# Channel-major rows and norms summed strip by strip in a hybrid decoder step on one core

### What is the reference?

```python
def rmsnorm(x, g):
    xf = x.astype(jnp.float32)
    xf = xf * lax.rsqrt(jnp.mean(xf * xf, axis=-1, keepdims=True) + EPS)
    return (xf * g.astype(jnp.float32)).astype(x.dtype)
...
    for i in range(DEPTH):
        mod = cs @ ada_w[i] + ada_b[i]
        sh1, sc1, g1, sh2, sc2, g2 = jnp.split(mod, N_ADA, axis=-1)
        h = rmsnorm(x, norm_mix_g[i]) * (1.0 + sc1[:, None]) + sh1[:, None]
        ...
        x = x + g1[:, None] * out
        h = rmsnorm(x, norm_ffn_g[i]) * (1.0 + sc2[:, None]) + sh2[:, None]
        x = x + g2[:, None] * swiglu(h, ffn_w_in[i], ffn_w_out[i])
    return rmsnorm(x, final_norm_g), jnp.stack(new_ret), jnp.stack(new_pool)
```

### What does the change do?

The host now hands over x, the conditioning vectors, gains, biases and the pooling history with channels first, and turns the outputs back itself, so the transposes, the copies behind them and the staging of rows are gone. ACT squares each strip of two chunks as soon as its residual is done (`square`), in the lap ahead of the norm, and DVE adds the strip to a running sum (`add_squares`); the splits ahead move between the residuals (`close_out`). PE sums once, six columns (`norm`). Then h is made chunk by chunk: DVE multiplies a chunk's prompt columns by gate and root at once (`prompt`), ACT adds the shift while it rounds, DVE makes the remainder (`low`), and PE waits for each chunk in the first half of a block. Sample columns: DVE multiplies all by the root and finishes the first four chunks, POOL finishes the other twelve (`samples_of`). POOL also places and copies the pooling history. The final norm is one operation a chunk, stored two chunks at a time.

```diff
+        sq = [silu_g[:, 2 * i:2 * i + 2, :] for i in range(2)]
+        sq_sum = v_tok[:, :, :].rearrange("p t d -> p (t d)")[:, 0:2 * T].rearrange("p (c t) -> p c t", c=2)
...
+            def samples_of(n, mod, shift):
+
+                pool.wait_ge(n_xr_s, n + 1)
+                for q in range(1, 4):
+                    t = (u_s[:, 4 * q:4 * q + 4, :, HIST:] if n == 2 else
+                         scratch[:, 4 * q:4 * q + 4, TP:T].rearrange("p c (b t) -> p c b t", b=NS))
+                    then(nc.gpsimd.tensor_tensor(t, t, by_token(gate_pool, 4 * q), ALU.mult))
+                    settle()
+                    nc.gpsimd.tensor_tensor(t, t, by_token(mod, shift + 4 * q), ALU.add).then_inc(n_smp_pool, 1)
...
+            act.dma_start(csT[:, :, :], a["c"]).then_inc(c_in, 16)
             act.dma_start(table[:, :], a["table"]).then_inc(const_in, 16)
-            act.dma_start(c_rows[0:1, :], a["c_prompt"]).then_inc(c_in, 16)
-            act.dma_start(c_rows[1:NC9, :], a["c_sample"]).then_inc(c_in, 16)
...
-            act.wait_ge(c_in, 32)
-            A(c_rows[0:NC9, :], c_rows[0:NC9, :], ACT.Silu).then_inc(c_silu, 1)
+            act.dma_start(ada_bT[:, :], a["ada_b"]).then_inc(rows_in, 16)
+            act.dma_start(gains[:, :], a["gains"]).then_inc(rows_in, 16)
+            act.wait_ge(c_in, 16)
+            A(csT[:, :, :], csT[:, :, :], ACT.Silu).then_inc(cs_ready, 1)
+            for q in range(4):
+                act.dma_start(X[:, 4 * q:4 * q + 4, :], a["x"][:, 4 * q:4 * q + 4, :]).then_inc(x_in, 16)
...
+            def square(n, s):
+
+                if n == 0:
+                    act.wait_ge(x_in, 16 * 4)
+                else:
+                    act.wait_ge(pair_free[s % 2], x_freed[n] + s // 2 + 1)
+                freed = 7 * n if s < 2 else 7 * n + max(1, s - 2)
+                if freed:
+                    act.wait_ge(n_part, freed)
+                A(sq[s % 2], X[:, 2 * s:2 * s + 2, :], ACT.Square).then_inc(n_sq, 1)
...
+                        if c == 2 or (q and c % 4 == 0):
+                            if q:
+                                act.wait_ge(n_smp_pool, 3 * n + q)
+                            else:
+                                act.wait_ge(n_smp, n + 1)
+                            A(h_hi[:, 4 * q:4 * q + 4, TP:T], scratch[:, 4 * q:4 * q + 4, TP:T], ACT.Copy).then_inc(n_hi_s, 1)
+                        A(h_hi[:, c, 0:TP], scratch[:, c, 0:TP], ACT.Identity, bias=bias).then_inc(n_hi, 1)
...
+            for s in range(8):
+                square(0, s)
...
+            def add_squares(n, s):
+
+                if s == 0:
+                    return
+                dve.wait_ge(n_sq, 8 * n + s + 1)
+                if s > 1:
+                    dve.wait_ge(n_part, 7 * n + s - 1)
+                V.tensor_tensor(sq_sum, sq[0] if s == 1 else sq_sum, sq[s % 2], ALU.add).then_inc(n_part, 1)
...
+                if ahead is not None:
+                    split(ahead)
+                dve.wait_ge(n_rstd, n + 1)
+                V.tensor_tensor(diag[:, :, :], ident.unsqueeze(1).broadcast_to([P, 3, P]),
+                                rstd[:, 0:3].unsqueeze(2).broadcast_to([P, 3, P]), ALU.mult).then_inc(n_diag, 1)
...
+                def prompt(c):
+                    t = u_p[:, c, HIST:] if n == 2 else scratch[:, c, 0:TP]
+                    V.scalar_tensor_tensor(t, X[:, c, 0:TP], gate_pool[:, c, 0:1], rb[:, 0:TP], ALU.mult, ALU.mult)\
+                        .then_inc(n_xr, 1)
...
+                    dve.wait_ge(n_hi, DC * rounded + c + 1)
+                    V.scalar_tensor_tensor(h_lo[:, c, 0:TP], scratch[:, c, 0:TP], mod[:, shift + c, 0:1],
+                                           h_hi[:, c, 0:TP].bitcast(F32), ALU.add, ALU.subtract).then_inc(h_ready, 1)
...
+                t = token_rows(0, 4)
+                then(times_root(0, 4))
+                prompt(0)
+                settle()
+                then(V.tensor_tensor(t, t, by_token(gate_pool, 0, 4), ALU.mult))
+                prompt(1)
+                settle()
+                V.tensor_tensor(t, t, by_token(mod, shift, 4), ALU.add).then_inc(n_smp, 1)
+                times_root(4, 12).then_inc(n_xr_s, 1)
+                prompt(2)
+                for c in range(3, DC):
+                    prompt(c)
+                    low(c - 3)
+                for c in range(DC - 3, DC):
+                    low(c)
...
+            def close_out(gate, chunk, n, first, ada=None):
+
+                for s in range(3 if first == 5 else 1, first):
+                    add_squares(n, s)
+                ahead = 0
+                for s in range(first, 8):
+                    if ada is not None:
+                        split(ada)
+                        ahead += 1
+                    residual(s, gate, chunk, s - 7 - ahead)
+                    if s < 7:
+                        add_squares(n, s)
+                add_squares(n, 7)
...
+            for c in range(DC):
+                ins = V.scalar_tensor_tensor(scratch[:, c, :], X[:, c, :], gains[:, GAIN_FINAL + c:GAIN_FINAL + c + 1],
+                                             rb, ALU.mult, ALU.mult)
+                if c % 2:
+                    ins.then_inc(y_scaled, 1)
...
+                        if fresh is not None and m == 0:
+                            pe_.wait_ge(h_ready, fresh + c + 1)
...
+                pe_.wait_ge(n_part, 7 * n + 7)
+                if n == 0:
+                    pe_.wait_ge(mod_dve, ADA0)
+                for t, rows in enumerate((P, P, NS * TS)):
+                    for half in range(2):
+                        ins = MM(mbank[0][0:rows, t:t + 1], sq_sum[:, half, P * t:P * t + rows], ones[:, 0:1],
+                                 start=half == 0, stop=half == 1)
...
```

433 lines of the change are left out of this document (164 added, 269 removed).

### What does the profiler show before the change?

The page is one execution under the profiler, slowest core; times in us unless marked ns, Lnnn a source line. Parts: engine busy times, 40 slices in busy tenths (PEclk is TensorE's granted clock), DMA queues, the critical chain, the costliest instruction groups (busy, mean ns, idle before and its releaser), DMA issues.

```text
span 3636.1 us, 62159 instructions
## 1 busy us (share of the span) xinstructions
PE 3414.2 (94%) x23769; PEld 3082.3 (85%) x23769; DVE 1759.4 (48%) x2693; ACT 1099.3 (30%) x1364; POOL 95.0 (3%) x149
## 2 busy tenths in 40 slices
PE   6699999999999986999999999998589999999997
PEld 2488888888888876899999999997479999999997
DVE  0333554635547357344444444445844444555555
ACT  0232332222322223323222222232333333333333
POOL 0000000000000000000000000000200000000000
PEclk6699999999999997999999999998799999999998
DMA  8665667576675644666666666664154444444442
GB/s 280 215 227 206 236 215 244 191 251 210 215 252 208 246 174 150 242 210 211 215 209 212 214 209 212 214 221 150 47 197 146 149 150 150 148 147 149 150 150 75
DMA packets 192401, 699.48 MB, mean 192 GB/s; under 512 B 21117, under 2 KB 21437, under 8 KB 191945
## 3 DMA queue, kind: packets, MB, share of 16 engines
q1 hardware_dynamic: 170816, 619.26, 50.2%
q0 software_dynamic: 20512, 74.97, 6.2%
q10 hardware_dynamic: 946, 3.37, 0.3%
HBM read 656.04 MB, written 41.48 MB: 192 GB/s over the span
## 4 chain that ended last, share of the span: by engine, by line
PE 87%; DVE 5%; DMA 4%; issue 2%; ACT 1%; SPq 0%; POOL 0%; ACTq 0%; DVEq 0%; POOLq 0%
PE pair L1153 26%; PE pair L1155 25%; PE pair L1154 24%; PE adab L1168 5%; DMA sb_raw<-in_ada_w 2%; DMA sb_raw<-in_ret_w_in 2%; DVE sb_silu_g L792 1%; DVE sb_w_lo L749 1%; PE m L1141 1%; PE m L1340 1%; DVE sb_big L1001 1%; PE m L1306 1%; PE pair L1141 1%; PE m L1182 0%; PE m L1336 0%
## 5 line engine op out<-in xcount | busy, mean ns | idle before, releaser
L749 DVE TENSOR_TENSOR sb_w_lo<-sb_raw,sb_w_hi 128x1024 fp32r<-128x1024 f32 x792 | 965.3, 1223 | 1375.4 <-ACT sb_w_hi L516 1372.4
L516 ACT ACTIVATE sb_w_hi<-sb_raw 128x1024 fp32r<-128x1024 f32 x792 | 837.7, 1060 | 2050.3 <-PE pair L1155 1009.0
L1153 PE MATMUL pair<-sb_h_hi,sb_w_hi 128*128 128x320 f32 x4416 | 1405.2, 318 | 36.5 <-DVE sb_h_lo L831 19.5
L1155 PE MATMUL pair<-sb_h_hi,sb_w_lo 128*128 128x320 f32 x4416 | 1369.9, 310 | 0.0
L1154 PE MATMUL pair<-sb_h_lo,sb_w_hi 128*128 128x320 f32 x4416 | 1369.4, 310 | 0.0
L1153 PEld LDWEIGHTS pair<-sb_h_hi,sb_w_hi 128*128 128x128 f32 x4416 | 835.1, 189 | 152.0 <-issue 105.1
L1154 PEld LDWEIGHTS pair<-sb_h_lo,sb_w_hi 128*128 128x128 f32 x4416 | 835.9, 189 | 0.0
L1155 PEld LDWEIGHTS pair<-sb_h_hi,sb_w_lo 128*128 128x128 f32 x4416 | 834.6, 189 | 0.0
L1153 PE MATMUL pair<-sb_y_hi,sb_w_hi 128*128 128x320 f32 x1920 | 600.9, 313 | 11.1 <-DVE sb_y_lo L989 10.6
L1154 PE MATMUL pair<-sb_y_lo,sb_w_hi 128*128 128x320 f32 x1920 | 595.2, 310 | 0.0
L1155 PE MATMUL pair<-sb_y_hi,sb_w_lo 128*128 128x320 f32 x1920 | 595.0, 310 | 0.0
(11 more groups left out here) (171 smaller groups left out, 1453.4 us busy)
## 6 DMA issues: line engine op xcount, KB each, us to landing
sb_raw<-in_ada_w SPq DMA_DIRECT2D x384, 512.0 KB, 3.6
sb_raw<-in_ffn_w_in SPq DMA_DIRECT2D x352, 512.0 KB, 3.6
sb_raw<-in_ret_w_in SPq DMA_DIRECT2D x192, 512.0 KB, 4.9
sb_raw<-in_ffn_w_out SPq DMA_DIRECT2D x176, 512.0 KB, 3.6
sb_big<-in_state_ret POOLq DMA_DIRECT2D x32, 1024.0 KB, 9.5
sb_raw<-in_ret_w_out SPq DMA_DIRECT2D x64, 512.0 KB, 4.0
out_state_ret_sample<-sb_big POOLq DMA_DIRECT2D x32, 1024.0 KB, 6.5
out_state_ret_prompt<-sb_o_s POOLq DMA_DIRECT2D x8, 512.0 KB, 5.0
```

The source lines that it names most:

```text
L516: A(w_hi[s][:, :, :], raw[C.n["unit"] % RAW_SLOTS][:, :, :], ACT.Copy).then_inc(hi_done, 1)
L749: V.tensor_tensor(w_lo[s][:, :, :], raw[slot][:, :, :], w_hi[s][:, :, :].bitcast(F32), ALU.subtract)\
L1153: MM(out, wh, hi[:, c, :], start=first and k == 0, stop=False)
L1155: ins = MM(out, wl, hi[:, c, :], start=False, stop=last and k == BK - 1)
```

### How fast was the old version?

| | |
|---|---|
| median of 3 runs | 3634.56 us (3632.96 to 3636.08) |
| profiled execution | 3637.65 us, span of its instructions 3636.1 us |
| PE busy, share of the span | 3414.2 us, 94% |
| DVE | 1759.4 us, 48% |
| ACT | 1099.3 us, 30% |
| POOL | 95.0 us, 3% |
| DMA traffic | 699.48 MB, 192 GB/s over the span |

### What happened to the run time?

Run time went down by 1.7%.

| | before | changed |
|---|---|---|
| median of 4 runs | 3635.32 us (3632.96 to 3639.52) | 3574.40 us (3567.99 to 3576.35) |
| profiled execution | 3637.65 us | 3572.51 us |
| span of its instructions | 3636.1 us | 3570.9 us |

The changed kernel takes 0.9828 of the time, 95% interval 0.9811 to 0.9845: 61 us less. The forecast was 3578, the range 3566 to 3605. The last two columns are the time of one event in both traces; a part is what their distance grows by. The last conditioning copy is ACT's copy for the last of the sixteen strips ("last copy" from here on), a first product is DVE's first multiplication of X by the root in a norm, and a closing lap is the output lap ahead of a norm.

A forecast was written before the change was run, and what follows sets the result against it. Only the joints count (start, five norms, end), bound by an engine chain mostly awaiting DVE, at the start by the weight stream. Nine terms sum to -58.0: 3579.7 against the profiled time, 3576.6 against the median; forecast 3578, range 3566 to 3605.

The forecast's parts named there:

- Start: Opening of the kernel: without PE's turns of x the weight stream runs on; -7.5 us (bounds -4 to -9).
- Norm 0: First norm: squares and sums move into the conditioning loop, leaving the fourth weight block late; -7.6 us (-6 to -9).
- Norm 1: Second norm: squares and additions run in the lap before, then one set of column sums; -4.5 us (-3 to -6).
- Norm 2 and pooling: Third norm and pooling: shorter chain, faster chunks, no waits for turned history; together -15 us (-9 to -17).
- Norm 3: Fourth norm: additions partly fill DVE's idle time before the seventh residual; first product earlier, -6.2 us (-4 to -8).
- the end: Final norm and output: short sums, one product a chunk, stores alongside, no transposes; -14.2 us (-11 to -16).
- Making h: Behind norms 0, 1 and 3: chunks feed PE one by one; -1 us for each norm (-2 to +5).
- 1: POOL's sample columns: elementwise operations are slow, the 58 us gain is gone at 3.9 us each; chance 0.04.
- 2: Norms 0 to 3: POOL and DVE delay each other, POOL's time is lost to DVE; +23 us, 3601; chance 0.11.
- 3: First blocks behind norms: PE's clock stays low when fed by chunks; +9.3 us in three norms, 3606; chance 0.08.
- 4: Start does not shorten: x lands late, squares hold the copies, fourth block late; +12 us, 3590; chance 0.12.
- Its signs of being wrong: POOL rows over 2 us, h remainders over 0.48, clock 0.5 through first blocks, PE waiting inside laps before norms 1, 2, last.

The follow-up runs named there:

- runs 5: Changed kernel with DVE's fourth remainder of weights moved from before the diagonal to behind it; 0.9802 of the kernel before, 3566.6 us.
- 9: Changed kernel with the fourth remainder behind the diagonal and, in closing laps, each residual ahead of the remainder of weights; 0.9790 of the kernel before, 3557.1 us.

### Why was the prediction right, and where it was off?

Its mechanism was right and five of its nine parts came within 1.3 us, but that the total came within 4 us is in part luck: what the start gained beyond its term made up for what norms 1 to 3 fell short by.

**The bound.** It held that the joints are bound by a chain in which DVE is the one awaited: runs 5 and 9 shorten DVE's chain alone, and the time falls by as much or more (7.8 and 17.3 us in the medians, for 5.9 and some 14 at the joints).

**Start, -14.0 for -7.5.** The mechanism was right, and the term mis-sized: "14 us at 120 instead of 319 GB/s leaves 8.7 us of transfer undone". It left out that the first strip starts 7.1 us earlier (8.90 for 16.01), so that the turns had also ended later than they would have alone, and it priced the stream at the loop's 319 GB/s, while it runs at some 410 here. Counted to the second strip's end, which came at 24.24 instead of 36.80, it would have been 12.6. The 2 us by which the squares were to hold the third copy were seen: TensorE waited 2.19 for it, and the dip to 98 GB/s follows. What that cost stays open, as no run takes those squares away.

**Norm 0, -7.6.** The first product came 14.6 behind the last copy, 14.5 forecast, by the fourth block that it named. That the number is exact is luck: the load went out 5.4 behind the last copy instead of 4.7 and landed in 4.4 instead of 4.9, and the whole distance is 13.4 to 15.1 in the nine profiles with this order.

**Norm 1, -3.2 for -4.5.** In the time scale before, the last addition ends at 1418.1 (1418.0 forecast), so the chain of 4.2 a strip was right, TensorE's wait of 2.6 us inside the lap included. The sum behind it had a slip: 1419.4 with 0.3, 1.2 and 2.64 makes 1423.5, not 1423.9, so its terms give -4.9. In that scale the first product came at 1425.2. Off were the six column sums, 2.45 instead of the 1.4 that was read from a set of three, and "fourth remainder 1.2 (it covers the root)": it holds the root, and from variance to first product it took 4.6 instead of 4.1.

**Norm 2 and pooling, -12.5 for -15.** The same two steps: first product -6.9 for -8.9. The chunks gave 1.5 for 1.2, the waits 4.2 for 4.9, since POOL's copies hold up two of DVE's short operations (the rows of L1131 and L1136).

**Norm 3, -5.6 for -6.2, and the end, -14.7 for -14.2.** In norm 3, counted from the sixth strip's residual, the fourth remainder ended at 2628.05 in the time scale before, 2628 forecast, but by another path: it stood behind the longer sums, not behind a late block. The held-up root then cost 0.6. At the end 1.0 lost in the sums came back, as the span ends 2.6 behind the last product instead of 4.0.

**Making h, -1 each.** The first chunk was ready at 5.3 instead of 4.4 behind the first product, by the two stretched remainders; the last at 16.9 (16.4). The first block's conditioning matmuls come 11.2 behind in norms 0 and 1, 10.3 in norm 3 (10.7). Of the -3.5 behind norm 0 and -3.4 behind norm 3 the first is within what that stage varies by. The second is 1.9 to 4.6 in the runs without an edit to h (935.9 to 938.7 us for this stage, 940.6 before), and its cause beyond the earlier blocks stays open.

**Rivals.** 1: a POOL operation takes 0.63 alone and 0.83 held up, 0.8 was taken; far from the 3.9 that eats the gain. 2: the delay exists, but it is 0.8 us in each of three norms, 0.9 in three roots and some 0.7 in the pooling, 5.8 instead of 23. By the rule of the Trainium skill (GPSIMD Engine Reference, Specifications) the sum was to be 35; the rule is right on who meets whom, and the trace sets the price. 3: the granted clock was 0.50 from 135.6 to 139.6, 1.00 from 142.2 to 145.4, after TensorE had run matmuls from 135.51 without a gap; the next three blocks run at 0.146 a matmul. In norms 1 and 3 too it was 0.50 at the start of the first block and 1.00 in the blocks behind it. 4: the start shortened by more than forecast, though the squares held the third copy by some 2 us.

**Its signs of being wrong.** Two of those named came true in small without turning the result: remainders of h longer than 0.48 (0.83 and 0.85, two in each norm that makes h), and TensorE waiting inside the lap before norm 1 (2.6 us at 1383.11).

### What carries over to other kernels?

Where a stage's stream stops, count the bytes to the next point at which all is in step again, at the rate that the stream has there, not at the rate of a later loop. An operation that is put "beside" another is only covered if the two don't hold each other up: read both rows, since the one that waits shows a longer duration (1.78 us for 0.88), not an idle time. When work moves into a lap, ask which engine the lap waits for; on a full engine it is the order, what covers a neighbour's latency, that gains.
